# Attention scores from 64-row operands, three score bank pairs shared with the modulation matmuls, and output-weight scaling on GpSimd

## The edit

Score matmuls read the 64 partitions of their own head from `qT`, `kT` and `kcT`; `qprep` and `qB` are gone. Scores and `mod` take turns on three pairs of banks, (0, 1), (2, 3) and (6, 7), each waiting for whoever emptied its pair three uses ago. The transposes of the attention output, which had bank 6, go in two halves into the free columns of the value banks 4 and 5. The later eight `mod` steps are read out of their bank one at a time instead of all at the end. `wscale` runs on GpSimd instead of VectorE.

```diff
-    out += [("qprep", 0), ("qprep", 1), ("qk", 0), ("qk", 1)]
+    out += [("qk", 0), ("qk", 1)]
...
-            if h == 0 and qt + 2 < NQ:
-                out += [("qprep", qt + 2)]
...
-    return [("pv", m)] + ([("ynorm", qt, h // 4)] if h in (3, 7) else []) + ([("yfin", qt - 1)] if h == 2 and qt else [])
+    return ([("pv", m)] + ([("ynorm", qt, h // 4)] if h in (3, 7) else []) + ([("yfin", qt - 1, 1)] if h == 2 and qt else [])
+            + ([("yfin", qt, 0)] if h == 6 else []))
...
-        def qk_banks(n):
-            return ((0, 1), (2, 3))[n % 2]
+
+        AUSES = [step for step in ORDER if step[0] in ("qk", "mod")]
+
+        def att_banks(use):
+            n = AUSES.index(use)
+            pair = (0, 2, 6)[n % 3]
+            if n < 3:
+                return pair, None, 0
+            kind, k = AUSES[n - 3]
+            if kind == "qk":
+                return pair, a_ex, k + 1
+            return (pair, v_gt, k + 1) if k < NGATE else (pair, v_m2, k - NGATE + 1)
...
-                    q.wait_ge(v_q0, qt + 1)
-                    q.wait_ge(g_qb, qt + 1)
-                    q.wait_ge(a_ex, n - 1)
-                    qap = (qT if h % 2 == 0 else qB)[:, hc, qt * 128:(qt + 1) * 128]
+                    if emptier is not None:
+                        q.wait_ge(emptier, count)
+                    qap = qT[hp, hc, qt * 128:(qt + 1) * 128]
                     for j in range(nl + 2):
-                        key = kT[:, hc, kts[j] * 128:(kts[j] + 1) * 128] if j < nl else kcT[:, hc, (j - nl) * 128:(j - nl + 1) * 128]
+                        key = kT[hp, hc, kts[j] * 128:(kts[j] + 1) * 128] if j < nl else kcT[hp, hc, (j - nl) * 128:(j - nl + 1) * 128]
...
                     q.wait_ge(v_on, 2 * qt - 1 + h // 4)
+                    q.wait_ge(v_yT, 2 * qt - 1 + h // 4)
...
-                    qt = step[1]
-                    q.wait_ge(v_on, 2 * qt + 2)
-                    q.wait_ge(v_yT, qt)
-                    tps = PS[6].bitcast(BF16)
-                    for c in range(4):
-                        mm = T.transpose(tps[:, c * 128:(c + 1) * 128], on[qt % 2][:, c * 128:(c + 1) * 128], ident[:])
+                    qt, half = step[1:]
+                    q.wait_ge(v_on, 2 * qt + half + 1)
+                    tps = PS[4 + half].bitcast(BF16)
+                    for c in range(2):
+                        mm = T.transpose(tps[:, 520 + c * 128:648 + c * 128], on[qt % 2][:, (2 * half + c) * 128:(2 * half + c + 1) * 128], ident[:])
...
+                elif kind == "mod":
+                    k = step[1] - NGATE
+                    ch = 24 + 2 * k
+                    q.wait_ge(p_mod, k + 1)
+                    V.tensor_tensor(modT[:, ch:ch + 2, :], PS[att_banks(step)[0]][:, 0:4].rearrange("p (c t) -> p c t", t=2),
+                                    bmT[:, ch:ch + 2].unsqueeze(2).broadcast_to([128, 2, 2]), ALU.add).then_inc(v_m2, 1)
...
-                elif kind == "qprep":
-                    qt = step[1]
-                    cs = slice(qt * 128, (qt + 1) * 128)
-                    q.wait_ge(p_vc, 2)
-                    q.wait_ge(a_q, TOTAL["q"])
-                    V.tensor_copy(qB[64:128, :, cs], qT[64:128, :, cs]).then_inc(v_qb, 1)
-                    q.wait_ge(v_qb, qt + 1)
-                    V.memset(qT[64:128, :, cs], 0.0).then_inc(v_q0, 1)
...
-                elif kind == "wscale":
-                    kc, o = step[1] // 4, (step[1] % 4) * 256
-                    q.wait_ge(d_wout, 32)
-                    q.wait_ge(v_gt, 4)
-                    V.tensor_tensor(wout[:, kc, o:o + 256], wout[:, kc, o:o + 256], gt1b[:, o:o + 256], ALU.mult).then_inc(v_ws, 1)
...
-                elif kind == "qprep":
-                    qt = step[1]
-                    q.wait_ge(p_vc, 2)
-                    G.memset(qB[0:64, :, qt * 128:(qt + 1) * 128], 0.0).then_inc(g_qb, 1)
+                elif kind == "wscale":
+                    kc, o = step[1] // 4, (step[1] % 4) * 256
+                    q.wait_ge(d_wout, 32)
+                    q.wait_ge(v_gt, 4)
+                    G.tensor_tensor(wout[:, kc, o:o + 256], wout[:, kc, o:o + 256], gt1b[:, o:o + 256], ALU.mult).then_inc(g_ws, 1)
```

More of the change, by code:

```diff
@@ L141, in schedule @@
     mods = [("mod", k) for k in range(len(MODS))] + [("modB",)]
-    out += [("qprep", 0), ("qprep", 1), ("qk", 0), ("qk", 1)]
+    out += [("qk", 0), ("qk", 1)]
     for n in range(NQ * 8):
-        qt, h = n // 8, n % 8
         if n + 2 < NQ * 8:
-            if h == 0 and qt + 2 < NQ:
-                out += [("qprep", qt + 2)]
             out += [("qk", n + 2)]
@@ L159, in schedule @@
             out += [("load", 0)]
-    out += pv_steps(NQ * 8 - 1) + [("yfin", NQ - 1)]
+    out += pv_steps(NQ * 8 - 1) + [("yfin", NQ - 1, 1)]
     assert not mods
@@ L326, in build @@
         on = [sb(r, f"on{i}", [128, 512], BF16) for i in range(2)]
-        qB = sb(r, "qB", [128, 4, NQT], BF16)
         wm = [sb(r, f"wm{i}", [128, 8, 256], BF16) for i in range(2)]
@@ L394, in build @@
             sem("v_" + n) for n in ("init", "mod", "A1", "A2", "gt", "xn", "hm", "h", "k", "u", "kc", "vc")]
-        v_w4, v_ln, v_ws, v_qb, v_q0, v_pb, v_rec, v_on, v_yT = [
-            sem("v_" + n) for n in ("w4", "ln", "ws", "qb", "q0", "pb", "rec", "on", "yT")]
+        v_w4, v_ln, v_m2, v_pb, v_rec, v_on, v_yT = [
+            sem("v_" + n) for n in ("w4", "ln", "m2", "pb", "rec", "on", "yT")]
         v_h20, v_xh, v_xm, v_rst2, v_hm2, v_h2, v_ds = [sem("v_" + n) for n in ("h20", "xh", "xm", "rst2", "hm2", "h2", "ds")]
         v_g1, v_gl, v_vl, v_dn, v_fin = [sem("v_" + n) for n in ("g1", "gl", "vl", "dn", "fin")]
-        g_ms, g_rst, g_qb, g_va, g_hid, g_ms3, g_rst3 = [
-            sem("g_" + n) for n in ("ms", "rst", "qb", "va", "hid", "ms3", "rst3")]
+        g_ms, g_rst, g_ws, g_va, g_hid, g_ms3, g_rst3 = [
+            sem("g_" + n) for n in ("ms", "rst", "ws", "va", "hid", "ms3", "rst3")]
         ORDER = schedule()
@@ L481, in pe @@
                     q.wait_ge(d_wm[k % 2], 16 * (k // 2 + 1))
+                    b0, emptier, count = att_banks(step)
+                    if emptier is not None:
+                        q.wait_ge(emptier, count)
                     if k < NGATE:
                         q.wait_ge(a_cr, 1)
-                        q.wait_ge(v_gt, k)
                         for kc in range(8):
-                            mm = T.matmul(PS[7][:, 0:256], crep[:, kc, :], w[:, kc, :], start=(kc == 0), stop=(kc == 7))
+                            mm = T.matmul(PS[b0][:, 0:256], crep[:, kc, :], w[:, kc, :], start=(kc == 0), stop=(kc == 7))
                         mm.then_inc(p_row, 1)
                     else:
-                        q.wait_ge(v_gt, NGATE)
                         for sub in range(2):
-                            col = 2 * ((k - NGATE) * 2 + sub)
                             for kc in range(8):
-                                mm = T.matmul(PS[7][:, col:col + 2], w[:, kc, sub * 128:(sub + 1) * 128], ccb[:, kc, :],
+                                mm = T.matmul(PS[b0][:, 2 * sub:2 * sub + 2], w[:, kc, sub * 128:(sub + 1) * 128], ccb[:, kc, :],
                                               start=(kc == 0), stop=(kc == 7))
@@ L561, in pe @@
                     kts, nl, _ = keys_of(qt)
-                    hc, b0 = h // 2, qk_banks(n)[0]
+                    hc, hp = h // 2, slice(64 * (h % 2), 64 * (h % 2) + 64)
+                    b0, emptier, count = att_banks(step)
                     if n == 0:
@@ L590, in pe @@
                 elif kind == "yfin":
-                    qt = step[1]
-                    q.wait_ge(v_on, 2 * qt + 2)
-                    q.wait_ge(v_yT, qt)
-                    tps = PS[6].bitcast(BF16)
-                    for c in range(4):
-                        mm = T.transpose(tps[:, c * 128:(c + 1) * 128], on[qt % 2][:, c * 128:(c + 1) * 128], ident[:])
+                    qt, half = step[1:]
[3 more added lines that the diff above has]
+                        mm = T.transpose(tps[:, 520 + c * 128:648 + c * 128], on[qt % 2][:, (2 * half + c) * 128:(2 * half + c + 1) * 128], ident[:])
                     mm.then_inc(p_fin, 1)
                 elif kind == "oh":
-                    q.wait_ge(v_yT, NQ)
+                    q.wait_ge(v_yT, 2 * NQ)
                     q.wait_ge(a_yc, 4 * NCB)
-                    q.wait_ge(v_ws, 32)
+                    q.wait_ge(g_ws, 32)
                     q.wait_ge(v_A2, 1)
@@ L733, in act @@
                     n = step[1]
-                    w, b0 = (keys_of(n // 8)[1] + 2) * 128, qk_banks(n)[0]
+                    w, b0 = (keys_of(n // 8)[1] + 2) * 128, att_banks(step)[0]
                     q.wait_ge(p_qk, n + 1)
@@ L826, in dve @@
                     q.wait_ge(p_row, n + 1)
-                    V.tensor_tensor(dst[:, o:o + 256], PS[7][:, 0:256], dst[:, o:o + 256], ALU.add).then_inc(v_gt, 1)
```

(21 more changed lines are left out.)

## What the kernel has to compute

```python
mod = (c_act @ w_mod[l] + b_mod[l])[:, None, :]                 # (B, 1, 6D)
sh1, sc1, gt1, sh2, sc2, gt2 = jnp.split(mod, 6, axis=-1)
...
s_loc = jnp.einsum('brnqhd,brnkhd->brnhqk', qb, kg, ...) * ATTN_SCALE + bias     # HEAD_DIM = 64, 8 heads
s_ctx = jnp.einsum('brnqhd,bchd->brnhqc', qb, k_ctx, ...) * ATTN_SCALE
p = jax.nn.softmax(jnp.concatenate([s_loc, s_ctx], axis=-1), axis=-1).astype(v.dtype)
out = (jnp.einsum('brnhqk,brnkhd->brnqhd', p[..., :n_keys], vg)
       + jnp.einsum('brnhqc,bchd->brnqhd', p[..., n_keys:], v_ctx))
...
x = x + gt1 * (jnp.concatenate([y_na, y_cv], axis=-1) @ w_out[l])
h2 = modulate(rms_norm(x, g_norm2[l]), sh2, sc2)
```

## Where the time went without the edit

| | |
|---|---|
| time, median of 3 runs | 1078.99 us (1078.81 to 1080.19) |
| the profiled execution's own time | 1083.64 us |
| its span, slowest core | 1082.5 us (cores 1064.2 to 1082.5) |
| granted TensorE clock, mean of a core | 0.940 to 0.949 |
| busy: TensorE, VectorE, ScalarE, GpSimd | 898.3, 686.4, 550.7, 331.3 us |
| attention exponentials, line 737 | x136, 117.4 us busy, 36.0 us idle before them |
| table multiplies, line 920 | x152, 65.6 us busy, mean 446 ns |
| largest groups of the chain of waits | up and down matmuls (lines 649, 656, 670): 13%, 13%, 12% |

### Its profile

One profiled execution on the slowest core, in us unless ns is written; L12 is line 12 of the kernel. 1 busy time (PEld: TensorE's weight loads), 2 busy tenths in 40 slices (PEclk: granted clock), 3 DMA queues, 4 the chain that ended last, 5 costly groups with the idle time before them and its releaser, 6 DMA issues.

```text
span 1082.5 us, 19930 instructions; the slowest of 8 cores (1064.2 to 1082.5 us)
## 1 busy us (share of the span) xinstructions
PE 898.3 (83%) x6820; PEld 502.8 (46%) x6820; DVE 686.4 (63%) x1042; ACT 550.7 (51%) x875; POOL 331.3 (31%) x359
## 2 busy tenths in 40 slices
PE   0378888888765568868898999999999999999993
PEld 0234433333342467657354554555555555555541
DVE  4434453625241758956389787787776776776786
ACT  1121433334235668768466655555555555555663
POOL 3010000000001111120000555566555555554673
PEclk9989989999967689988999899999999999999996
DMA  9993213040327195590242320606005104200113
GB/s 153 201 197 71 76 40 106 18 109 10 98 59 183 15 143 75 65 142 9 99 137 78 57 52 7 112 1 99 19 1 93 25 2 77 42 0 2 79 78 155
DMA packets 60867, 80.74 MB, mean 75 GB/s; under 512 B 4449, under 2 KB 46689, under 8 KB 60770
## 3 DMA queue, kind: packets, MB, share of 16 engines
q0 software_dynamic: 38592, 37.27, 23.4%
q1 hardware_dynamic: 22178, 42.21, 13.3%
HBM read 99.38 MB, written 8.39 MB: 100 GB/s over the span
## 4 chain that ended last, share of the span: by engine, by line
PE 54%; DVE 13%; DMA 9%; issue 9%; ACT 8%; SPq 4%; POOL 1%; another core or an unknown queue 1%; DVEq 0%; ACTq 0%; POOLq 0%
PE psbig L649 13%; PE psbig L656 13%; PE psbig L670 12%; PE psbig L464 6%; SPq L1112 4%; DMA sb_wm<-w_mod 4%; PE psbig L617 3%; ACT sb_pT L737 3%; DMA sb_xt<-x 3%; PE psbig L577 2%; PE psbig L545 2%; DMA sb_bst<-btab 1%; DVE sb_rsd L896 1%; DVE sb_xm L993 1%; DVE sb_tm L903 1%
## 5 line engine op out<-in xcount | busy, mean ns | idle before, releaser
L1067 POOL TENSOR_TENSOR sb_vl<-sb_vl,sb_v 128x410 f32<-128x410 f32 (+1 forms) x110 | 120.6, 1096 | 282.9 <-DVE sb_vl L987 282.8
L670 PE MATMUL psbig<-sb_wdn,sb_hid 128*128 128x512 bf16 x704 | 167.8, 384 | 10.1 <-POOL sb_hid L1074 8.8
L464 PE MATMUL psbig<-sb_hT,sb_win 128*128 128x512 bf16 (+3 forms) x672 | 148.6, 380 | 32.5 <-ACT sb_sg L704 18.9
L649 PE MATMUL psbig<-sb_h2T,sb_wupg 128*128 128x412 bf16 (+1 forms) x880 | 172.5, 339 | 0.9 <-DVE sb_gl L984 0.9
L656 PE MATMUL psbig<-sb_h2T,sb_wupv 128*128 128x412 bf16 (+1 forms) x880 | 171.2, 337 | 0.0
L1074 POOL TENSOR_TENSOR sb_hid<-sb_sl,sb_vl 128x410 bf16<-128x410 f32 (+1 forms) x110 | 133.0, 1209 | 23.7 <-POOL sb_vl L1067 23.4
L737 ACT ACTIVATE sb_pT<-psbig 128x896 bf16<-128x896 f32 (+1 forms) x136 | 117.4, 903 | 36.0 <-PE psbig L577 32.6
L772 ACT ACTIVATE sb_gl<-psbig,sb_fcb,sb_fcw 128x410 f32<-128x410 f32 (+1 forms) x110 | 75.7, 688 | 100.5 <-PE psbig L649 100.5
L649 PEld LDWEIGHTS psbig<-sb_h2T,sb_wupg 128*128 128x128 bf16 x880 | 86.2, 98 | 75.5 <-issue 3.1
L993 DVE TENSOR_TENSOR sb_xm<-psbig,sb_xm 128x1024 f32<-128x1024 f32 x96 | 116.0, 1215 | 6.9 <-PE psbig L670 6.9
L656 PEld LDWEIGHTS psbig<-sb_h2T,sb_wupv 128*128 128x128 bf16 x880 | 86.1, 98 | 67.4 <-issue 0.4
(11 more groups left out here) (126 smaller groups left out, 1171.7 us busy)
## 6 DMA issues: line engine op xcount, KB each, us to landing
sb_xt<-x SPq DMA_DIRECT2D x19, 512.0 KB, 6.2
sb_wm<-w_mod POOLq DMA_DIRECT2D x16, 512.0 KB, 7.8
sb_xr<-x SPq DMA_DIRECT2D x16, 512.0 KB, 3.7
out<-sb_xm SPq DMA_DIRECT2D x16, 512.0 KB, 2.6
sb_u<-sb_ub SPq DMA_DIRECT2D x64, 109.5 KB, 2.3
sb_wupg<-w_up POOLq DMA_DIRECT2D x4, 1024.0 KB, 10.9
sb_wupv<-w_up POOLq DMA_DIRECT2D x4, 1024.0 KB, 15.0
sb_wdn<-w_down POOLq DMA_DIRECT2D x4, 1024.0 KB, 19.2
```

The source lines that it names most:

```text
L464: mm = T.matmul(ps[:, 0:n], lhs(kc), rhs(kc), start=(kc == 0), stop=(kc == 7))
L649: mm = T.matmul(PS[bg][:, 0:no + 2], wupg[s][:, kc, i * 128:(i + 1) * 128], h2T[:, kc, o0:o0 + no + 2], start=(kc == 0), stop=(kc == 7))
L670: mm = T.matmul(PS[b0 + half][:, :], hid[:, i, t * 128:(t + 1) * 128], wdn[s][:, i, half * 512:(half + 1) * 512], start=(i == 0), stop=(i ...
L1067: G.tensor_tensor(vl[k][:, 0:no], vl[k][:, 0:no], v2[k][:, 0:no], ALU.add).then_inc(g_va, 1)
```

## Expected

ScalarE was taken to pace attention at 0.88 us a tile, except where VectorE's output-weight multiplies made it wait. Gains of 5 + 1 + 1.5 less 1 for risk gave 6.5 us: 1072.5 us, range 1066 to 1080.

## Timing with the edit

New time over old: 1.0429, so slower.

| | before | changed |
|---|---|---|
| time, median | 1079.59 us | 1127.17 us |
| ratio of the runs compared | | 1.0429, interval 1.0397 to 1.0461 |
| span of the profiled execution | 1082.5 us | 1130.5 us |
| granted TensorE clock, mean of a core | 0.940 to 0.949 | 0.874 to 0.896 |
| first to last attention exponential | 364.4 to 516.8 us | 363.9 to 564.3 us |

The kernel is 4.3% slower, about 46 us.

A forecast was written before the change was run, and what follows sets the result against it.

The forecast's parts named there:

- That score matmuls over 64 rows take as long as over 128: In attention, score matmuls of 64 rows were taken to last as long as those of 128, with no cost in the sum.
- The clock: In attention, half-filled score matmuls drop TensorE's clock for most of the stage, 1.13 us a tile: 20 us; slower 0.14.
- The price of GpSimd's multiplies of the output weights: In attention, GpSimd's accesses might slow VectorE's bf16 multiplies and take half the gain; 1 us set aside for that risk.
- The 5 us from freeing VectorE: In attention, moving 32 output-weight multiplies off VectorE lets ScalarE lead again; 5 of about 6 us taken as gain.
- The third pair of score banks, 1 to 2 us: In attention, a third bank pair lets a score tile run ahead and hides part of short TensorE stalls; 1.5 us summed.
- The 1 us at the start: At attention's start, the first score matmul no longer waits for copy and clear: about 1 us gained, an estimate.

## Afterwards

### Why the prediction was wrong

The main cause of the measured outcome, 4.3% slower, is in two halves of similar size. With the score matmuls over 64 rows alone the kernel was 22.0 us slower (2.03%); with the multiplies of the output weights on GpSimd alone it was 17.4 us slower (1.61%). The new bank pairs and half transposes alone cost 2.8 us (0.26%).

- **That score matmuls over 64 rows take as long as over 128**, so that the rows cost nothing, was the first step that failed. Back to back they do, but the value matmuls beside them contract over 128 rows, and each change of height costs TensorE about 0.1 us, two per tile (0.81 us a tile against 0.60 at the high clock, 1.35 against 1.13 at the low). With one of seven score matmuls over 64 rows, which has both changes and nothing else, the kernel was 4.0 us slower. The Trainium skill, TensorEngine Tiling (Array Packing), section Key Properties, says that changing the tiling mode drains TensorE. The traces fit that, with 0.1 us a change; they do not show whether a drain is what takes it.
- **The clock** falling to its lower level for most of the stage was named as the strongest way to slower, priced at 20 us, and given too little chance (0.14 for slower in all). It came true. When all scores ran over 64 rows, TensorE's clock was at its lower level (0.50, 1.2 GHz) on all eight cores from 480 to 520 us, with TensorE busy for nearly the whole time; when six of the seven ran over 128, it was 0.84 to 0.99 there. Between these two kernels lie 18 us. What failed at 64 rows was above all the way back up. The same work ran at 1.00 on one core from 394 to 460 us, and each of the 32 rises within attention, over all cores of the two kernels with all scores over 64 rows, came directly behind eight modulation matmuls of 128 rows and 256 columns; once these had ended and the clock had fallen, it stayed down until the output projection. With score matmuls half of whose rows were cleared, as in the kernel before, it came back without them within some microseconds of a wait. The profile before showed that, and nothing of 64 rows, so it could not settle the chance. Why the rows count is open. That 20 us lies near the 22.0 is in part luck: a tile at the low clock cost 1.35 us, not the 1.13 of the forecast, and not all tiles ran there. The Trainium skill, TensorE: Matmul & The Clock Gate, section What's actually happening, ties the clock to how busy TensorE has been. Here TensorE was busy for 20 of 20 us by the profile and the clock stayed low, so busy time as the profile counts it does not decide alone, and the measurement stands.
- **The price of GpSimd's multiplies of the output weights** was the step with the largest error in its term: 1 us set aside, for VectorE's multiplies being slowed, where 17.4 us were lost. Its multiply was sized rightly (0.7 us forecast, 0.71 us measured), and so was the fear for VectorE's bf16 multiplies. What was missed is that GpSimd does them in runs. They waited for nothing of their own tiles, so it had up to seven ready at once, and one VectorE multiply of 0.49 us then took up to 4.5 us, with the value matmuls, the next scores and the clock behind it. When each was made to wait for the VectorE multiply of its own tile, rows of up to four remained, and the loss fell from 17.4 to 7.7 us. The Trainium skill, SBUF — State Buffer, section SBUF: two separate sides, describes an exclusive lock between the two engines, held for a whole instruction. The traces agree that one blocks the other, but here VectorE was shut out for most of a run of six or seven instructions, not one.
- **The 5 us from freeing VectorE** rested on a sound reading (VectorE was busy 26.35 of 28 us in the stretch with the weight multiplies, and TensorE waited 4.4 us for it there), but the time was not freed. With the weight multiplies on GpSimd alone, 13.3 us of them left VectorE and its table multiplies grew by 13.8 us. No run shows a gain.
- **The third pair of score banks, 1 to 2 us**, was a gain in the forecast; with the half transposes that it came with it is a loss of 2.8 us. The value matmuls share their bank with the transposes now and waited 14.6 us for the copies out of it, where the scores had waited 11.3 us for exponentials: one wait was exchanged for another.
- **The 1 us at the start**, from a first score matmul that waits for no copy and clear, is there: from the end of VectorE's last multiply ahead of attention to the first score matmul it was 1.3 us (360.93 to 362.23) and is 0.25 (361.43 to 361.68).

### What to carry to other kernels

Before dropping zero-filled rows from matmuls that run beside full ones, look at what brings the stage's clock back up after a wait: here the padding cost 0.8 us of VectorE per block of 128 queries (a copy of 0.29 and a clear of 0.49 us) and was worth 22 us. Work moved from VectorE to GpSimd is not gone from VectorE when both read SBUF: price it as time VectorE may be shut out, and look in the schedule for places where GpSimd will have several such operations ready in a row. Transposes that share a bank with their consumer's output bring a wait of their own. And when an experiment paces an engine, read its timeline to see whether the rows are really broken up.

### What the runs showed of the hardware that was not expected

- TensorE's clock can stay at its lower level under uninterrupted work: 64-row score matmuls (7 x 128 columns) alternating with 128-row value matmuls (7 x 65 columns) held 0.50 from 480 to 520 us on every core; with six of the seven over 128 rows the clock was 0.84 to 0.99 there, waits included.
- The same 64-row work can also run at the upper level: 1.00 from 394 to 460 us on core 0 of the kernel with the 64 rows alone. In the two kernels with all scores over 64 rows all 32 rises within attention came directly behind eight matmuls of 128 rows and 256 columns; in the kernel before, 7 of 32.
- A change between 64-row and 128-row matmuls costs about 0.1 us at either clock (0.81 against 0.60 us a tile at the upper level, 1.35 against 1.13 at the lower).
- A VectorE bf16 multiply of 640 columns took 4.5 us instead of 0.49 beside GpSimd multiplies in a row, a bf16 copy 3.64 us instead of 0.29, while reads of PSUM (the normalising multiply, 425 ns in all kernels) kept their time.
